# Reordering the event list of a front stage: one block's queries first, spare projections moved, the last block's builds spread

## What was changed

The order of `mains`, `beside`, `ready` and the block-4 part of `todo` is changed, and with it the bank each build uses. In block 1 one Fourier projection (u, 1, 3) moves behind the q, kv and kr projections; in block 2 (u, 2, 3) moves behind block 4's kr. X, R and S of tile 11 move up. Other S events move behind a projection after their R. Block 1's builds may start at the seventh projection instead of the eighth, block 4's at place 20 instead of 22, with queries dealt first and 4.0 builds for each of the last projections. Attention's first product also waits for the last users of banks 5 to 7, and the DMA transposes from tile 14 on wait for the projection that now uses their buffer last.

```diff
-    mains = [("u", 1, 2), ("u", 1, 3), ("q", 1, 0), ("q", 1, 1), ("kv", 1), ("kr", 1), ("q", 2, 0), ("q", 2, 1), ("kv", 2), ("kr", 2), ("u", 2, 0),
-             ("kv", 3), ("kr", 3), ("u", 2, 1), ("u", 2, 2), ("u", 2, 3), ("q", 4, 0), ("q", 4, 1), ("kv", 4), ("kr", 4)] + [("u", 4, c) for c in range(4)]
-    beside = {0: [("X", 8), ("X", 9), ("R", 4)], 1: [("S", 4), ("X", 10), ("B", 0)], 2: [("X", 11), ("R", 5), ("S", 5)],
-              4: [("nq", 1), ("X", 12)], 5: [("nk", 1), ("Nq", 1)], 6: [("X", 13), ("R", 6), ("Nk", 1), ("S", 6)], 7: [("X", 14)],
-              8: [("nq", 2), ("X", 15), ("R", 7), ("S", 7)], 9: [("nk", 2), ("X", 16)], 10: [("Nq", 2), ("Nk", 2), ("X", 17), ("R", 8)], 11: [("S", 8)],
-              12: [("nk", 3)], 13: [("Nk", 3)], 18: [("nq", 4)], 19: [("nk", 4)], 20: [("Nq", 4)], 21: [("Nk", 4)]}
-    ready = {0: 0, 1: 7, 2: 11, 3: 14, 4: 22}
+    mains = [("u", 1, 2), ("q", 1, 0), ("q", 1, 1), ("kv", 1), ("kr", 1), ("u", 1, 3), ("q", 2, 0), ("q", 2, 1), ("kv", 2), ("kr", 2), ("u", 2, 0),
+             ("kv", 3), ("kr", 3), ("u", 2, 1), ("u", 2, 2), ("q", 4, 0), ("q", 4, 1), ("kv", 4), ("kr", 4), ("u", 2, 3)] + [("u", 4, c) for c in range(4)]
+    beside = {0: [("X", 8), ("X", 9), ("R", 4)], 1: [("S", 4), ("X", 10), ("X", 11), ("R", 5), ("B", 0)], 2: [("S", 5)],
+              3: [("nq", 1)], 4: [("X", 12), ("nk", 1), ("Nq", 1)], 5: [("Nk", 1)], 6: [("X", 13), ("R", 6)], 7: [("S", 6), ("X", 14)],
+              8: [("nq", 2), ("X", 15), ("R", 7)], 9: [("nk", 2), ("S", 7), ("X", 16)], 10: [("Nq", 2), ("Nk", 2), ("X", 17), ("R", 8)],
+              12: [("nk", 3), ("S", 8)], 13: [("Nk", 3)], 17: [("nq", 4)], 18: [("nk", 4)], 19: [("Nq", 4)], 20: [("Nk", 4)]}
+    ready = {0: 0, 1: 6, 2: 11, 3: 14, 4: 20}
     todo = [(p, x) for p in (0, 1, 2) for x in queries(p) + keys(p)] + [(3, x) for x in keys(3)]
     k, b = keys(4), queries(4)
-    todo += [(4, x) for x in k[:2] + [x for y in zip(b, k[2:]) for x in y] + b[len(k) - 2:]]
+    todo += [(4, x) for x in b[:2] + [x for y in zip(k, b[2:]) for x in y] + k[len(b) - 2:]]
...
-        credit += 2.6 if n < 14 else 3.0 if n < 20 else 3.0
+        credit += 2.6 if n < 14 else 3.0 if n < 20 else 4.0
...
                 e.wait_ge(v_bv, 7)
+                for b in (5, 6, 7):
+                    released(last[b])
...
-                e.wait_ge(p_kr, 2)
+                e.wait_ge(p_u, 8)
```

## The computation

```python
h_lat = modulate(rms_norm(x, g_pre_mix[l]), sh_m, sc_m)
p_lat = h_lat @ w_in[l]
u_f, q_a, kv_a, kr_raw = jnp.split(
    p_lat, [FOURIER_WIDTH, KV_COL, KV_COL + KV_LORA_RANK], axis=-1)
...
kn_l, v_l = mla_keys_values(kv_a, g_kv_a[l], w_kv_b[l])   # rms_norm, then a matmul
kr_l = axial_rope(kr_raw, row, col)
kn_c, v_c = mla_keys_values(kv_a_c, g_kv_a[l], w_kv_b[l]) # the context tokens
...
qn_l, qr_l = mla_queries(q_a, g_q_a[l], w_q_b[l])         # rms_norm, then a matmul
qr_l = axial_rope(qr_l, row, col)
attn_l = mla_attention(qn_l, qr_l, k_nope, k_rope, v_all)
four_l = fourier_mix(u_f, w_fourier[l])
y_lat = jnp.concatenate([four_l, attn_l], axis=-1) @ w_out[l]
```

## The kernel as it stood

| what | value |
|---|---|
| median of 3 runs | 926.82 us (925.78 to 958.77) |
| the profiled execution's own time | 925.13 us |
| its span, slowest core (core 1) | 923.6 us |
| PE busy | 854.9 us, 93% |
| ACT busy | 440.7 us, 48% |
| DVE busy | 325.0 us, 35% |
| POOL busy | 185.8 us, 20% |
| spans of the 8 cores | 916.2 to 923.6 us |
| granted TensorE clock, per core | 0.984 to 0.988 |

### Its profile

One profiled execution on the slowest core, in us unless ns is written; L12 is line 12 of the kernel. 1 busy time (PEld: TensorE's weight loads), 2 busy tenths in 40 slices (PEclk: granted clock), 3 DMA queues, 4 the chain that ended last, 5 costly groups with the idle time before them and its releaser, 6 DMA issues.

```text
span 923.6 us, 17683 instructions; the slowest of 8 cores (916.2 to 923.6 us)
## 1 busy us (share of the span) xinstructions
PE 854.9 (93%) x6287; PEld 430.3 (47%) x6287; DVE 325.0 (35%) x553; ACT 440.7 (48%) x664; POOL 185.8 (20%) x206
## 2 busy tenths in 40 slices
PE   0768797999999999999999999999999999999997
PEld 0333243665555565555444444444444444444443
DVE  1227478863333555556252232111112212211112
ACT  4048655999999999999441111111111111111111
POOL 3043312000000332333351110013331000000332
PEclk9979899999999999999999999999999999999999
DMA  8997669456512452432988989395331664400232
GB/s 179 188 219 195 140 114 178 84 121 150 93 21 93 76 132 93 110 119 72 154 236 151 140 130 168 50 130 144 114 115 46 92 91 60 68 12 1 93 136 92
DMA packets 82516, 106.15 MB, mean 115 GB/s; under 512 B 30832, under 2 KB 60016, under 8 KB 82304
## 3 DMA queue, kind: packets, MB, share of 16 engines
q0 software_dynamic: 37792, 46.47, 34.2%
q1 hardware_dynamic: 44640, 58.55, 21.2%
HBM read 125.58 MB, written 16.78 MB: 154 GB/s over the span
## 4 chain that ended last, share of the span: by engine, by line
PE 83%; DMA 5%; DVE 4%; issue 3%; POOL 1%; ACT 1%; SPq 1%; DVEq 0%; another core or an unknown queue 0%; POOLq 0%; ACTq 0%
PE ps L842 16%; PE ps L862 16%; PE ps L847 16%; PE ps L671 12%; PE ps L695 7%; PE ps L561 5%; DMA win<-w_in 4%; PE ps L761 3%; PE ps L830 2%; PE ps L730 1%; SPq L1541 1%; DMA xT<-xs 1%; PE ps L754 1%; DVE rq L1086 1%; ACT PT L972 1%
## 5 line engine op out<-in xcount | busy, mean ns | idle before, releaser
L972 ACT ACTIVATE PT<-ps 128x1024 bf16<-128x1024 f32 x230 | 228.2, 1035 | 9.6 <-PE ps L671 5.3
L847 PE MATMUL ps<-h2T,wst 128*128 128x512 bf16 x704 | 166.3, 379 | 0.0
L842 PE MATMUL ps<-h2T,wst 128*128 128x512 bf16 x704 | 166.3, 379 | 0.0
L671 PE MATMUL ps<-QT,KT 96*128 96x512 bf16 x512 | 162.8, 381 | 2.4 <-ACT PT L972 1.8
L984 ACT ACTIVATE sg<-ps 128x512 f32<-128x512 f32 x88 | 52.5, 596 | 232.2 <-PE ps L842 232.2
L862 PE MATMUL ps<-wd,act 128*128 128x512 bf16 x704 | 152.3, 379 | 0.0
L1317 DVE TENSOR_TENSOR act<-sg,ps 128x512 bf16<-128x512 f32 x88 | 60.5, 687 | 219.6 <-PE ps L847 219.3
L695 PEld LDWEIGHTS ps<-Vt,PT 128*128 128x128 bf16 x1840 | 84.7, 97 | 60.7 <-issue 15.2
L862 PEld LDWEIGHTS ps<-wd,act 128*128 128x128 bf16 x704 | 68.9, 98 | 83.0
L847 PEld LDWEIGHTS ps<-h2T,wst 128*128 128x128 bf16 x704 | 68.9, 98 | 83.1 <-issue 0.2
L842 PEld LDWEIGHTS ps<-h2T,wst 128*128 128x128 bf16 x704 | 68.7, 98 | 83.0 <-issue 0.4
(11 more groups left out here) (179 smaller groups left out, 749.0 us busy)
## 6 DMA issues: line engine op xcount, KB each, us to landing
wst<-w_gate POOLq DMA_DIRECT2D x10, 1024.0 KB, 11.8
wst<-w_up POOLq DMA_DIRECT2D x10, 1024.0 KB, 17.0
xst<-x SPq DMA_DIRECT2D x16, 512.0 KB, 9.6
wring<-w_ada POOLq DMA_DIRECT2D x4, 2048.0 KB, 18.0
p7x<-x SPq DMA_DIRECT2D x16, 512.0 KB, 4.7
x1s<-p7x SPq DMA_DIRECT2D x16, 512.0 KB, 3.0
p7x<-x1s SPq DMA_DIRECT2D x16, 512.0 KB, 3.9
out<-p7x SPq DMA_DIRECT2D x15, 512.0 KB, 2.9
```

Source lines behind the costliest of these rows:

```text
L671: s = e.matmul(pb(n % 5), lhsT=k_of(h, n % 18), rhs=QTl[tq][0:96, h, :], start=True, stop=True)
L842: m = e.matmul(pb(6), lhsT=wst[k % 2][0][:, kc, fi * 128:(fi + 1) * 128], rhs=h2T[tok // 512][:, kc, :], start=kc == 0, stop=kc == 7)
L847: m = e.matmul(pb(7), lhsT=wst[k % 2][1][:, kc, fi * 128:(fi + 1) * 128], rhs=h2T[tok // 512][:, kc, :], start=kc == 0, stop=kc == 7)
L972: e.activation(out=pt_of(m)[:], in_=psum[:, n0 % 5:n0 % 5 + k, :].rearrange("p a b -> p (a b)"), func=AF.Exp).then_inc(a_exp, 1)
```

## Timing with the edit

Change in run time: +1.0%.

| | before | after |
|---|---|---|
| median | 926.3 us | 934.4 us |
| ratio after to before | | 1.0105 (95% interval 1.0073 to 1.0138) |
| first attention score, mean of cores | 155.1 us | 157.9 us |
| first to last score of attention, mean of cores | 283.5 us | 288.6 us |

The kernel became slower: the medians differ by 8.1 us, and the ratio says 0.7 to 1.4%. In the profiled execution of the changed kernel cores 4 and 5 ran at a clock of 0.95 over the whole span, and in that of a later experiment cores 6 and 7; they were disturbed and are in none of the means. Core 1 is shown.

What follows compares the result with a forecast made beforehand. TensorE was taken to bound the span (93% busy), with gains possible only in the front before about 157 us: 0.5 + 2.5 + 0.5 = 3.5 us off 926.8 gives 923.3 us, range 919 to 927.5.

Steps and rivals of the forecast that it cites:

- No work is added or removed. [...] What can change is only this idle time: Front, 80 to 160 us: matmuls, copies and transposes stay the same; only TensorE's about 16.5 us of idle time can change.
- The attention and the channel mixer behind keep their order, so the gain should last to the end.: Behind the front: order is unchanged, so the 3.5 us gained in the front should last to the kernel's end.
- The wait for the second block's transposed tiles: Front, TensorE's largest wait, 5.3 us for the second block's transposed input: 0.5 us shorter, first transpose pair some 0.4 us sooner.
- The forecast's way to a slower kernel: Second block: squares and normalization ahead of input scaling on ScalarE delay SyncE's transposes; wait grows 4 us, about 928 us.
- The end of the front: Last projections before attention: starting the last block's builds two projections earlier spreads VectorE work, saving 2.5 of 4.8 us idle.
- the small waits between: Front, between the two main places: waits of 1.6 us for a rotary product and 2.2 us for keys, perhaps 0.5 us goes.

## Afterwards

### Why the prediction was wrong

**The main cause.** One move cost the whole loss: the Fourier projection of block 2 that was moved behind the last block's projections. With it alone moved back, the changed kernel took 925.45 us against 925.8 before (ratio 1.000, 0.999 to 1.001), where the whole change took 934.4 against 926.3. More than half of that came from a load that hangs on that projection's event: with the load alone put back the kernel took 929.9 us, and with the load alone made late the kernel before took 932.1 us.

**"No work is added or removed. [...] What can change is only this idle time", TensorE's in the front.** This step failed first. The matmuls were the same, but the event list also times DMAs. GpSimd issued a 2 MB load at 143.5 us and not at 128.6, together with a second one, and the pair ran on into attention: the second landed at 179.7 us instead of 161.0, and from 165 to 175 us the DMA engines were busy 0.94 of the time where they had been idle (0.01). The forecast goes through what the moves do to TensorE, VectorE, ScalarE and SyncE and has nothing on what GpSimd does at the event that moved.

**"The attention and the channel mixer behind keep their order, so the gain should last to the end."** This failed by 5.1 us (283.5 to 288.6). TensorE stalled 0.9 to 2.3 us there (1.8 on average), and spent 8.5 us of attention on average at the lower level of its clock (1.2 GHz), against 0.9 us before. With the load put back the stall was gone, 3.8 us were left at the lower level, and attention took 284.7 us. The sum fits: 1.8 us of stall and half of 4.7 us at half clock are some 4.1 us, and 3.9 were measured. Why TensorE stalled is open: that its instructions came late behind the load is read from the order of the DMA packets and from the stall's place, which was the same on every core (behind 378 TensorE instructions from the first score). The Trainium skill ("TensorE: Matmul & The Clock Gate", What's actually happening) says that the lower clock is the default and activity releases it; the trace agrees, since the level fell within 1.6 us of the stall's end on five of the six cores and came back while TensorE worked. On the sixth, whose stall was the shortest (0.93 us), it did not fall.

**The wait for the second block's transposed tiles, forecast 0.5 us shorter.** The forecast said that scaling a tile earlier does not bring its transposes forward. That held: the scaling began 1.6 us earlier on core 1 and the second pair of transposes was issued 1.05 us later. But it also had the first pair issued 0.4 us sooner; it was issued 1.3 us later, and the wait grew from 3.1 to 4.2 us on average. The forecast's way to a slower kernel had this wait growing by 4 us. It grew by 1, and was not the reason: with the one projection moved back it was still 4.0 us, and nothing was lost.

**The end of the front, forecast 2.5 us shorter.** The mechanism was right, the size was off: the two waits of 1.1 us for VectorE fell to 0.2, but from the last block's first Fourier projection to the first score only 0.9 us went on core 1 (16.1 to 15.2) and 1.2 us on average. The 2.5 us were taken out of 4.8 us of idle time between 140 and 160 us; only 2.7 of those lay in this stretch, and 2.0 stayed. With the one projection moved back the first score came 1.1 us earlier than before (154.0 against 155.1). That is a single profile, and two other kernels with the old order had 154.5 and 155.0. The 0.5 us for the small waits between came about in sum: the wait for a rotary product (1.0 on average) went and that for the keys fell by 0.3, while the one for the rotary keys grew by 0.8.

**A new wait that was not in the sum.** With the projection gone from in front of it, the last block's first query projection came to stand earlier, and waited up to 3.1 us (2.5 on average) for tiles whose transposes were issued later: on core 1 the last two at 120.5 and 122.2 us, where they had been issued at 116.1 and 118.0. The pair ahead of them in SyncE's list was late by as much (113.9 for 109.4). Moving the scaling of the last two tiles earlier did not help (933.9 us with that alone): with the load put back too, SyncE still had six other DMAs to issue first. With the load put back but the projection still moved, 4.2 us of loss remained (929.9 against 925.7).

**The added waits, not priced at all.** A few semaphore waits ahead of the first value product lengthened TensorE's gap there from 0.52 to 1.05 us (0.95 in the changed kernel), and put alone into the kernel before they cost 1.4 us, just clear of the noise (927.2 against 925.8, ratio 1.0013, 1.0001 to 1.0026). That is about what the better end of the front gives.

### What to carry to other kernels

When an event of a shared schedule moves, list for every engine, the DMA issuers too, what it does at that event; a load that hangs on it moves along. A bulk load that leaves later is not free though its data comes in time: it fills the DMA engines in another stage, and small transfers there come late; here one did by some 3 us, and so, by the order of the packets, did the instructions. This kernel, whose TensorE has no slack, paid for such a stall twice, once as idle time and once at the lower clock behind it. And a projection that looks free to move may be what covers another tile's DMA.

### What the runs showed of the hardware

- TensorE stalled 0.9 to 2.3 us with nothing to wait for in the profile (1.5 to 3.4 us with two tiles scaled earlier) while the second of two 2 MB loads issued together was being moved, and did not when the first of them had left 15 us earlier. In the changed kernel the 16,384-byte instruction packet started at instruction 321 to 378 behind the first score instead of 185 to 203. Each stall lay behind instruction 378, at times from 170 to 178 us.
- With the same late load in the kernel before, VectorE waited 2.6 to 3.2 us for a small DMA instead, and attention lost 6.8 us, where the load's place cost it 3.9 us in the changed kernel. Which of the two delays came depended on the order around it.
- Of TensorE's clock: in that kernel a stall of 2.5 us on core 1 was followed by more than 10 us at half clock, in which TensorE was busy throughout (170 to 180 us, busy 10.00, clock 0.50).
